# Two modulation rows summed over partitions from a rounded and a rest part, a quarter per unit of work

## The chip, the cores and the metric

One core of one Trainium2 chip runs the kernel. The metric is device time in microseconds of one execution; the median of several is given. An execution can also be profiled, and such a profile is what the rows below are from. The engines are TensorE (PE in the rows; its weight loads are PEld), VectorE (DVE), ScalarE (ACT), GpSimd (POOL) and SyncE, whose queue (SPq) issues the DMAs.

## The reference

Two transformer blocks over 256 tokens of width 2048 are computed in float32. The first is a mixer (pooling heads and a gated recurrence) and an MLP. The second is modulated by a vector c:

```python
silu_c = silu(c)
m_l = (silu_c @ ada_w + ada_b).reshape(1, 6, 2048)        # six modulation vectors
n_l = modulate(rmsnorm(h), m_l[0], m_l[1])                 # shift, scale
z = gelu(n_l @ w_in);  u, v = split(z)                     # 4096 each
s = einsum(w_s, rmsnorm(v) * g_v) + b_s                    # spatial mixing
h = h + m_l[2] * ((u * s) @ w_out)                         # first gate
n_l = modulate(rmsnorm(h), m_l[3], m_l[4])
h = h + m_l[5] * conv_ffn(n_l)                             # second gate
out = rmsnorm(h)
```

The change touches only how m_l[2] and m_l[5], the two gates, come into being.

## The kernel before

All large matrix products run on TensorE in three passes of rounded fp32 operands. A weight tile of 128x1024 float32, a **unit**, arrives in one of four slots (`raw`); ScalarE rounds it into `whi` (`split`, L642) and VectorE subtracts for the rest `wlo` (`split`, L1027). TensorE multiplies hi by hi, hi by lo and lo by hi (`token_unit`, L366). A **group** is eight units that sum into two PSUM banks, so 512 output columns for all 256 tokens. Every engine walks through the same list of groups with a function `body` (L651 on ScalarE, L1046 on VectorE) or `group` (L380 on TensorE). Step i of `body` for group j splits unit i of the group with an offset of four (the ring's length): ScalarE may write the slot of unit i + 4 only when TensorE has used unit i, and only when its raw weights have arrived. In the last step of a group, i = 7, an engine first evaluates the finished group (`evac`) and then splits. What else is to be done after a step stands in a function `after(i)` behind the split. Every engine works in program order.

The groups in question: G_AV to G_AV + 7 make the v half (their `evac` on ScalarE is `gelu_v`, L900: two gelus and two sums of squares). G_AU to G_AU + 3 make a part of u, G_AU + 4 to G_AU + 7 multiply by w_out (their `evac` on VectorE is `gated`, L1432), and G_AU + 8 to G_AU + 15 do the same for the other half.

The modulation vectors are made beside this by VectorE. Tiles of `ada_w` arrive in a ring of two (`aring`), and VectorE adds tile times c into `aacc` (L1043), 32 tiles for one vector, four per group (`ada_tile`, L62): after steps 1, 3, 5 and 7, but in the last of eight groups after steps 0 to 3. SyncE issues the tile's DMA in the same queue as the raw weights, where a tile waits until VectorE has used the one two before it (`ada`, L287). After the 32 tiles, `aacc` holds for each partition a part of the vector, and it has to be summed over the 128 partitions. For the first four vectors TensorE transposes. For the two gates it multiplies by a matrix of ones (`ada_row`, L440): four plain fp32 matmuls of 128x512, one per 512 columns, into the four banks `mis`, so that each partition gets the sum. They stand after unit 6 of group G_AV + 7 (L575) and after unit 6 of group G_AU + 7 (L609). VectorE then adds the bias (`gate_take`, L1066, called at L1452 and L1463): for the first gate after step 1 of group G_AU, for the second after step 7 of group G_AU + 7. GpSimd clears `aacc` after each sum (L1016), and VectorE waits for that before the next vector's first tile. The ones are written by VectorE at the start (L1263).

Of the kernel before, what the change touches and what calls it, by code (L numbers as in the profile page):

```python
# [4 lines left out]
F32 = mybir.dt.float32  # L5
F32R = mybir.dt.float32r
# [5 lines left out]
P = 128  # L12
# [57 lines left out]
def build(nc, xt, wstream, astream, cT, adab, gains, rows, gvrow, cwp, bsp, wsT, poolw, poolp, lbl, masks, corr,  # L70
          eye_in, out):
    ctx = ExitStack()
    with ctx:
# [4 lines left out]
        def region(size):  # L78
            o = at[0]
            at[0] += size  # L80
            assert at[0] <= base + SPAN, at[0] - base
            return o

        def place(name, offset, shape, dt=F32):
            return nc.alloc_sbuf_tensor_at(name, shape, dt, offset=offset)
# [19 lines left out]
        xn = place("xn", o_t, [P, 3, 2, T])  # L105
        t0 = place("t0", o_t + 2 * KB, [P, 2, NC])
        t1 = place("t1", o_t + 6 * KB, [P, 2, NC])
        gvb = place("gvb", o_t, [P, NC])
        wide = place("wide", o_vs, [P, 2 * NC])
        vs = place("vs", o_vs, [P, 2, NC])  # L110
# [47 lines left out]
        geff = place("geff", region(64), [P, KT])  # L158
        asum = place("asum", region(64), [P, KT])
        eye = place("eye", region(512), [P, P])  # L160
        ones = place("ones", region(512), [P, P])
        one = place("one", region(32), [P, 1])
        eps = place("eps", region(32), [P, 1])
        junk = place("junk", region(64), [P, 16])
# [42 lines left out]
        gate_ready = sem("gate_ready")  # L207
        ada_used = sem("ada_used")
        ada_sum = sem("ada_sum")
        ada_read = sem("ada_read")  # L210
        aacc_clear = sem("aacc_clear")
        y_ready = sem("y_ready")
# [137 lines left out]
        def _(pe):  # L350
# [86 lines left out]
                                      eye[:, :])  # L437
                mm.then_inc(ada_sum, 1)

            def ada_row(v):  # L440
                pe.wait_ge(ada_used, (v + 1) * ADA_PER_VEC)
                for c in range(4):
                    mm = pe.matmul(mis[c][:, :], ones[:, :], aacc[:, c * NC:(c + 1) * NC], start=True, stop=True)
                mm.then_inc(ada_sum, 2)

            def level(hf, l):
                i = l % 2
# [122 lines left out]
            for g in range(8):  # L570
                def between(u, g=g):
                    if g == 0:
                        entering(2)(u)
                    if g == 7 and u == 6:
                        ada_row(4)  # L575
                group(G_AV + g, xs, wait=normed(2), between=between)

            def spatial(g):
# [9 lines left out]
            for half in range(2):  # L588
                for p in range(4):
                    g = 4 * half + p  # L590

                    def between(u, p=p, g=g):
                        if u == 2 and p:
                            pe.wait_ge(hid_lo, 2 * (H_A + g - 1))
                            hidden_to_features(H_A + g - 1, 2)
                        if u == 4:
                            if not p:
                                pe.wait_ge(ada_read, 5 + half)
                            if not g:
                                pe.wait_ge(ws_arrived, 16 * 8)  # L600
                            spatial(g)
                    group(G_AU + 8 * half + p, xs, wait=normed(2), between=between)
                for g in range(4):
                    def between(u, g=g):
                        if g == 0 and u == 2:
                            pe.wait_ge(hid_lo, 2 * (H_A + 4 * half + 3))
                            hidden_to_features(H_A + 4 * half + 3, 2)
                        if half == 0 and g == 3 and u == 6:
                            ada_row(5)  # L609
                    group(G_AU + 8 * half + 4 + g, hs, wait=lambda u: (hid_lo, 2 * (H_A + 4 * half) + u + 1),  # L610
                          between=between)

# [10 lines left out]
        def _(act):  # L623
# [134 lines left out]
                ins.then_inc(mix_hi, 1)  # L758

            act.wait_ge(cst, 1)  # L760
            sqrt_table()
            for i in range(4):
                act.wait_ge(x_arrived[i], 16)
# [133 lines left out]
            split(first_unit(G_AV) + RING - 1)  # L897
            features(2, G_AV)

            def gelu_v(j, g):  # L900
                act.wait_ge(unit_used, evac_at(j))
                for b in range(2):
                    dst = vtok[:, b, g * NC:(g + 1) * NC]
                    act.activation(dst, bank[2 * (j % 2) + b][:, :], ACT.Gelu_apprx_tanh).then_inc(bank_free, 1)
                    act.wait_ge(bank_free, 2 * j + b + 1)
                    square_sum(t0[:, b, :], dst, ssv[:, b, g:g + 1])

            for g in range(8):
                body(G_AV + g, lambda: gelu_v(G_AV + g, g), done=RING if g == 0 else 0)
            act.activation(cell(), one[:, :], ACT.Copy).then_inc(ssv_ready, 1)  # L910
            act.wait_ge(var_v, 1)
            act.activation(rv[:, :], rv[:, :], ACT.Sqrt, bias=eps[:, :], scale=1.0 / AV).then_inc(sd_v, 1)
# [16 lines left out]
            for half in range(2):  # L929
                for p in range(4):  # L930
                    g = 4 * half + p
                    body(G_AU + 8 * half + p, lambda: gelu_u(G_AU + 8 * half + p, g),
                         after=lambda i: hidden_hi(H_A + g - 1, 4 * (p - 1), 2) if i == 3 and p else None)
                for g in range(4):
                    def after(i, g=g):
                        if i == 3 and g == 0:
                            hidden_hi(H_A + 4 * half + 3, 12, 2)
                        if half and g == 3 and i == 5:
                            sqrt_table()
                    body(G_AU + 8 * half + 4 + g, (lambda g=g: gated_squares(S_ATT, g, 0)) if half else None,  # L940
                         after=after, last=not (half and g == 3))
# [50 lines left out]
        @block.gpsimd  # L992
        def _(pool):
            def args(hf, l):
                i, m = l, LEVELS[l]
                n = 4 * T // (2 * m)
                if hf * 8 + l >= 2:
                    pool.wait_ge(h_ops, hf * 8 + l - 1)
                v = halves(bb[:, :], m)
                end = v[:, :, 0, m - 1:m].to_broadcast([P, n, m])  # L1000
                o = arg[:, i % 2, :, :].rearrange("p s (n m) -> p s n m", m=m)
                pool.tensor_tensor(o[:, 0], end, v[:, :, 0, :], ALU.subtract)
                if m == 128:
                    pool.tensor_copy(o[:, 1], v[:, :, 1, :]).then_inc(h_arg, 1)
                else:
                    pool.tensor_tensor(o[:, 1], v[:, :, 1, :], end, ALU.subtract).then_inc(h_arg, 1)

            for hf in range(2):
                pool.wait_ge(lg_sum, hf + 1)
                for l in range(len(LEVELS)):  # L1010
                    args(hf, l)
            pool.wait_ge(bank_free, 2 * G_MLP)
            pool.memset(aacc[:, :], 0.0).then_inc(aacc_clear, 1)
            for v in range(VECS - 1):
                pool.wait_ge(ada_sum, 2 * v + 2)
                pool.memset(aacc[:, :], 0.0).then_inc(aacc_clear, 1)  # L1016

        @block.vector
        def _(dve):
# [38 lines left out]
            def ada_take(v):  # L1058
# [4 lines left out]
                link(ins)  # L1063
                dve.tensor_tensor(mod[:, v, :], asum[:, :], ab[:, v, :], ALU.add).then_inc(ada_read, 1)

            def gate_take(v, gate, r):  # L1066
                dve.wait_ge(row_arrived[r], 16)
                dve.wait_ge(ada_sum, 2 * v + 2)
                for c in range(4):
                    o = gate[:, c * NC:(c + 1) * NC]  # L1070
                    ins = dve.tensor_tensor(o, mis[c][:, :], o, ALU.add)
                ins.then_inc(ada_read, 1)
# [187 lines left out]
                link(dve.tensor_tensor(lbt[:, :], lb2[:, 0, :], lbm[:, :], ALU.mult))  # L1260
                link(dve.tensor_scalar(oml[:, :], lbt[:, :], -1.0, 1.0, ALU.mult, ALU.add))

            dve.memset(ones[:, :], 1.0)  # L1263
            dve.memset(eps[:, :], EPS)
            dve.memset(one[:, :], 1.0).then_inc(cst, 1)
            dve.memset(kl[:, :, :], 0.0)
            dve.memset(ones128[:, :], 1.0)
            link(dve.memset(sc[:, :, :, :, :], 0.0))
            variance(S_X, 2)
            split(0)  # L1270
# [131 lines left out]
                     first=lambda i: split(first_unit(G_AV) + RING - 1) if i == 0 else None)  # L1402

            for g in range(8):
                body(G_AV + g, None, done=RING if g == 0 else 0)
            dve.wait_ge(ssv_ready, 1)
            dve.tensor_reduce(rv[:, :], ssv[:, :, :], AX.X, ALU.add).then_inc(var_v, 1)
            dve.wait_ge(sd_v, 1)
# [35 lines left out]
            for half in range(2):  # L1444
                for p in range(4):
                    g, j = 4 * half + p, G_AU + 8 * half + p

                    def after(i, p=p, g=g):
                        if i == 0:
                            scaled_v(g)  # L1450
                        if i == 1 and not g:
                            gate_take(4, gate2, ROW_GATE)  # L1452
                        if i == 3 and p:
                            hidden_lo(H_A + g - 1, 4 * (p - 1), 2)
                    body(j, lambda: spatial_gate(j, g), after=after)
                for g in range(4):
                    j = G_AU + 8 * half + 4 + g

                    def after(i, g=g):
                        if i == 3 and g == 0:  # L1460
                            hidden_lo(H_A + 4 * half + 3, 12, 2)
                        if half == 0 and g == 3 and i == 7:
                            gate_take(5, gate5, ROW_GATE2)  # L1463
                    body(j, lambda: gated(j, g, gate2, half), after=after, last=not (half and g == 3))
            dve.scalar_tensor_tensor(out=geff[:, :], in0=mod[:, 3, :], scalar=1.0, in1=gain[:, 3, :],
                                     op0=ALU.add, op1=ALU.mult)
# [154 lines left out]
```

## Time and profile before

| | us |
|---|---|
| median of 3 runs | 2468.22 (2468.14 to 2468.44) |
| profiled execution | 2465.83 |
| its span, first to last instruction | 2464.0 |
| TensorE busy in the span | 2401.7 (97%) |
| VectorE busy | 1633.9 (66%) |
| ScalarE busy | 1162.9 (47%) |
| GpSimd busy | 58.8 (2%) |

The mean granted clock of TensorE is 0.991 of its full speed. Busy time of TensorE is the union of its matmuls, which overlap in the records; the distance between the starts of two matmuls tells the rate. The shares are averages over the span and don't tell where an engine waits for another; that is read from timelines and from the chain of work that ended last.

### The profile page before, as it was taken

The page shows a single profiled execution, that of the slowest core. Times are in us where ns is not written, and L with a number is a line of the kernel's source. Part 1 is how long each engine was busy: PE and PEld are TensorE (multiplying, and loading weights), DVE is VectorE, ACT ScalarE, POOL GpSimd, SP SyncE. Part 2 cuts the span into 40 slices and gives each one's busy share as a digit, 9 for nine tenths or more (in the row PEclk, how much of TensorE's full clock was granted, in tenths as well). Part 3 has the DMA queues.
Part 4 walks back from the last instruction along what each step waited for, and adds up shares of the span by engine and source line. Part 5 has one row for each costly group of instructions (what it writes and reads, how often), then busy time and mean ns, then how long its engine had stood idle before and what let it go on. Part 6 is the DMA issues. An engine that isn't in the chain of part 4 may idle for free.

```text
span 2464.0 us, 33317 instructions
## 1 busy us (share of the span) xinstructions
PE 2401.7 (97%) x13408; PEld 2104.7 (85%) x13408; DVE 1633.9 (66%) x1872; ACT 1162.9 (47%) x1420; POOL 58.8 (2%) x42
## 2 busy tenths in 40 slices
PE   7999999999999999997999999999999999999997
PEld 7989787888888888886888888888999899989996
DVE  5884656777677677687666777555666566665665
ACT  6553445544544534546544443445545344444443
POOL 0330000000000000000000000000000000000000
PEclk9999999999999999999999999999999999999999
DMA  6435465888888888875987886564555655555554
GB/s 233 137 126 163 165 190 187 304 286 276 285 282 282 272 282 289 277 272 192 343 289 262 277 299 217 185 205 146 183 191 184 195 171 197 183 193 180 190 179 145
DMA packets 152200, 549.18 MB, mean 223 GB/s; under 512 B 17776, under 2 KB 19056, under 8 KB 151280
## 3 DMA queue, kind: packets, MB, share of 16 engines
q1 hardware_dynamic: 152048, 547.05, 65.6%
q8 instruction: 108, 1.77, 0.3%
q14 instruction: 44, 0.36, 0.0%
HBM read 544.89 MB, written 2.10 MB: 222 GB/s over the span
## 4 chain that ended last, share of the span: by engine, by line
PE 93%; DVE 3%; ACT 2%; issue 1%; DMA 0%; SPq 0%; POOL 0%; DVEq 0%; ACTq 0%
PE bank L375 21%; PE bank L376 21%; PE bank L377 21%; PE bank L361 9%; PE bank L362 9%; PE bank L363 9%; PE mis L459 1%; PE mis L429 1%; PE mis L406 1%; PE mis L584 1%; DVE wlo L1032 1%; ACT whi L649 0%; DMA raw<-wstream 0%; ACT wide L640 0%; PE mis L436 0%
## 5 line engine op out<-in xcount | busy, mean ns | idle before, releaser
L1032 DVE TENSOR_TENSOR wlo<-raw,whi 128x1024 fp32r<-128x1024 f32 x824 | 1002.0, 1224 | 722.7 <-ACT whi L649 719.9
L649 ACT ACTIVATE whi<-raw 128x1024 fp32r<-128x1024 f32 x824 | 864.8, 1058 | 1038.7 <-PE bank L377 700.6
L361 PE MATMUL bank<-xs,whi 128*128 128x256 f32 x1792 | 510.2, 285 | 1.5 <-issue 0.8
L362 PE MATMUL bank<-xs,whi 128*128 128x256 f32 x1792 | 508.1, 284 | 0.0
L363 PE MATMUL bank<-xs,wlo 128*128 128x256 f32 x1792 | 508.0, 283 | 0.0
L375 PE MATMUL bank<-whi,hs 128*128 128x512 f32 x1248 | 486.9, 390 | 0.0
L376 PE MATMUL bank<-whi,hs 128*128 128x512 f32 x1248 | 485.6, 389 | 0.0
L377 PE MATMUL bank<-wlo,hs 128*128 128x512 f32 x1248 | 485.6, 389 | 0.0
L375 PE MATMUL bank<-whi,xs 128*128 128x512 f32 x1152 | 455.7, 396 | 4.3 <-DVE wlo L1032 2.8
L377 PE MATMUL bank<-wlo,xs 128*128 128x512 f32 x1152 | 449.6, 390 | 0.0
L376 PE MATMUL bank<-whi,xs 128*128 128x512 f32 x1152 | 449.4, 390 | 0.0
L361 PEld LDWEIGHTS bank<-xs,whi 128*128 128x128 f32 x1792 | 345.1, 193 | 2.4 <-issue 1.2
L362 PEld LDWEIGHTS bank<-xs,whi 128*128 128x128 f32 x1792 | 345.2, 193 | 0.1
L363 PEld LDWEIGHTS bank<-xs,wlo 128*128 128x128 f32 x1792 | 345.0, 193 | 0.0
L377 PEld LDWEIGHTS bank<-wlo,hs 128*128 128x128 f32 x1248 | 234.3, 188 | 48.7
L375 PEld LDWEIGHTS bank<-whi,hs 128*128 128x128 f32 x1248 | 234.3, 188 | 48.5 <-issue 0.2
L376 PEld LDWEIGHTS bank<-whi,hs 128*128 128x128 f32 x1248 | 234.3, 188 | 48.2 <-issue 0.2
L375 PEld LDWEIGHTS bank<-whi,xs 128*128 128x128 f32 x1152 | 217.2, 189 | 50.1 <-issue 6.5
L377 PEld LDWEIGHTS bank<-wlo,xs 128*128 128x128 f32 x1152 | 216.8, 188 | 45.8
L376 PEld LDWEIGHTS bank<-whi,xs 128*128 128x128 f32 x1152 | 217.2, 189 | 43.8 <-issue 0.2
L1043 DVE SCALAR_TENSOR_TENSOR aacc<-aring,sc_c,aacc 128x1024 f32<-128x1024 f32 x192 | 245.5, 1279 | 1.6 <-DMA aring<-astream 1.3
L1481 DVE SCALAR_TENSOR_TENSOR zt<-bank,cw,zt 128x255 f32<-128x255 f32 x176 | 74.7, 476 | 1.6
(161 smaller groups left out, 988.9 us busy)
## 6 DMA issues: line engine op xcount, KB each, us to landing
raw<-wstream SPq DMA_DIRECT2D x824, 512.0 KB, 4.4
aring<-astream SPq DMA_DIRECT2D x192, 512.0 KB, 4.9
x<-xt SPq DMA_DIRECT2D x4, 512.0 KB, 6.6
gate<-rows SPq DMA_DIRECT2D x2, 1024.0 KB, 7.5
gvb<-gvrow SPq DMA_DIRECT2D x8, 256.0 KB, 5.2
out<-acc SPq DMA_DIRECT2D x2, 768.0 KB, 4.4
pw<-poolw SPq DMA_DIRECT2D x1, 1024.0 KB, 9.3
gmix<-rows SPq DMA_DIRECT2D x1, 1024.0 KB, 7.7
```

Source lines behind the costliest of these rows:

```text
L361: pe.matmul(o, whi[:, slot, c], h, start=st, stop=False, skip_group_check=True)
L362: pe.matmul(o, whi[:, slot, c], l, start=False, stop=False, skip_group_check=True)
L363: mm = pe.matmul(o, wlo[:, slot, c], h, start=False, stop=sp_, skip_group_check=True)
L375: pe.matmul(o, h, whi[:, slot, c], start=first and k == 0, stop=False)
L376: pe.matmul(o, l, whi[:, slot, c], start=False, stop=False)
L377: mm = pe.matmul(o, h, wlo[:, slot, c], start=False, stop=last and k == UK - 1)
L406: mm = pe.transpose(o, src, eye[:, :])
L429: mm = pe.transpose(mis[pair + m // 2][:, (m % 2) * T + b * P:(m % 2) * T + (b + 1) * P], t1[:, b, m * P:(m + 1) * P], eye[:, :])
L649: act.activation(whi[:, slot, :], raw[:, slot, :], ACT.Copy).then_inc(hi_ready, 1)
L1032: dve.tensor_tensor(wlo[:, slot, :], raw[:, slot, :], whi[:, slot, :].bitcast(F32), ALU.subtract).then_inc(lo_ready, 1)
L1043: dve.scalar_tensor_tensor(out=a, in0=aring[:, k % 2, :], scalar=sc_c[:, kt:kt + 1], in1=a, op0=ALU.mult, op1=ALU.add).then_inc(ada_used, 1)
L1481: ins = dve.scalar_tensor_tensor(out=o, in0=bank[2 * (j % 2) + b][:, s:s + T - 1], scalar=cw[:, tile:tile + 1, tap], in1=o, op0=ALU.mult, ...
```

## The change

For the two gates the part of each partition is now split in the same way as the weights: ScalarE rounds a quarter of `aacc` (512 columns) into `ahi`, VectorE subtracts for the rest `alo`, and TensorE multiplies the ones by both, two passes into the same bank. `ahi` and `alo` have one buffer each (where `t1` lies). A quarter is done per unit of work. ScalarE's and VectorE's parts stand after steps 4, 5, 6 and 7 of group G_AV + 7 (first gate) and of group G_AU + 7 (second gate). TensorE's stand after units 5, 6 and 7 of that group and after unit 0 of the group that follows it. ScalarE waits for quarter c - 1 to be summed before it writes quarter c. The second gate's `gate_take` moves to step 1 of group G_AU + 8. GpSimd's clear waits for four summed quarters. The matrix of ones becomes a rounded type and is written at the start by ScalarE, a copy of another matrix of ones that VectorE sets earlier than it did.

```diff
+        ahi = place("ahi", o_t + 6 * KB, [P, NC], F32R)
+        alo = place("alo", o_t + 8 * KB, [P, NC], F32R)
-        ones = place("ones", region(512), [P, P])
+        ones = place("ones", region(512), [P, P], F32R)
...
-            def ada_row(v):
-                pe.wait_ge(ada_used, (v + 1) * ADA_PER_VEC)
-                for c in range(4):
-                    mm = pe.matmul(mis[c][:, :], ones[:, :], aacc[:, c * NC:(c + 1) * NC], start=True, stop=True)
-                mm.then_inc(ada_sum, 2)
+            def ada_row(r, c):
+
+                pe.wait_ge(row_lo, 4 * r + c + 1)
+                pe.matmul(mis[c][:, :], ones[:, :], ahi[:, :], start=True, stop=False)
+                pe.matmul(mis[c][:, :], ones[:, :], alo[:, :], start=False, stop=True).then_inc(row_sum, 1)
...
-                    if g == 7 and u == 6:
-                        ada_row(4)
+                    if g == 7 and u > 4:
+                        ada_row(0, u - 5)
...
+                        if u == 0 and not p:
+                            ada_row(half, 3)
...
-                        if half == 0 and g == 3 and u == 6:
-                            ada_row(5)
+                        if half == 0 and g == 3 and u > 4:
+                            ada_row(1, u - 5)
...
+            act.activation(ones[:, :], ones128[:, :], ACT.Copy).then_inc(one_ready, 1)
             sqrt_table()
...
+            def row_part(r, c):
+                act.wait_ge(ada_used, (5 + r) * ADA_PER_VEC)
+                if c:
+                    act.wait_ge(row_sum, 4 * r + c)
+                act.activation(ahi[:, :], aacc[:, c * NC:(c + 1) * NC], ACT.Copy).then_inc(row_hi, 1)
...
-                body(G_AV + g, lambda: gelu_v(G_AV + g, g), done=RING if g == 0 else 0)
+                body(G_AV + g, lambda: gelu_v(G_AV + g, g), done=RING if g == 0 else 0,
+                     after=lambda i: row_part(0, i - 4) if g == 7 and i > 3 else None)
...
+                        if half == 0 and g == 3 and i > 3:
+                            row_part(1, i - 4)
...
-                pool.wait_ge(ada_sum, 2 * v + 2)
+                if v < 4:
+                    pool.wait_ge(ada_sum, 2 * v + 2)
+                else:
+                    pool.wait_ge(row_sum, 4)
...
+            def row_rest(r, c):
+                dve.wait_ge(row_hi, 4 * r + c + 1)
+                dve.tensor_tensor(alo[:, :], aacc[:, c * NC:(c + 1) * NC], ahi[:, :].bitcast(F32), ALU.subtract
+                                  ).then_inc(row_lo, 1)
...
-                dve.wait_ge(ada_sum, 2 * v + 2)
+                dve.wait_ge(row_sum, 4 * (v - 3))
...
-                body(G_AV + g, None, done=RING if g == 0 else 0)
+                body(G_AV + g, None, done=RING if g == 0 else 0,
+                     after=lambda i: row_rest(0, i - 4) if g == 7 and i > 3 else None)
...
+                        if i == 1 and half and not p:
+                            gate_take(5, gate5, ROW_GATE2)
...
-                        if half == 0 and g == 3 and i == 7:
-                            gate_take(5, gate5, ROW_GATE2)
+                        if half == 0 and g == 3 and i > 3:
+                            row_rest(1, i - 4)
```

## Rows read from the trace of the kernel before

**Rows 1.** The page: the chain of work that ended last, shares by engine.

```profile
PE 93%; DVE 3%; ACT 2%; issue 1%; DMA 0%; SPq 0%; POOL 0%; DVEq 0%; ACTq 0%
```

**Rows 2.** Busy us (count): PE, PEld, DVE, ACT, POOL; clock, DMA share, GB/s.

```profile
1310.00:1330.00 20.00, 20.00 (x82) 15.22 (x81) 11.35 (x13) 11.29 (x16) 1.81 (x1) 1.00 0.70 243
```

**Rows 3.** TensorE's timeline, end of G_AV+7: start, us, engine, line, operation.

```profile
1310.00 0.39 PE L375 MATMUL bank<-whi,xs 128*128 128x512 f32 x1
...
1312.73 3.60 PE L443 MATMUL mis<-aacc,ones 128*128 128x512 f32 x8
...
1316.39 0.39 PE L376 MATMUL bank<-whi,xs 128*128 128x512 f32 x1
...
1318.93 0.39 PE L375 MATMUL bank<-whi,xs 128*128 128x512 f32 x1
```

**Rows 4.** Timeline of ScalarE there; in brackets the idle time before and its releaser.

```profile
1305.60 1.06 ACT L649 ACTIVATE whi<-raw 128x1024 fp32r<-128x1024 f32 x1 [5.15 <-DMA raw<-wstream]
...
1311.35 1.06 ACT L649 ACTIVATE whi<-raw 128x1024 fp32r<-128x1024 f32 x1 [2.17 <-DMA raw<-wstream]
...
1319.13 0.60 ACT L904 ACTIVATE vtok<-bank 128x512 f32<-128x512 f32 x1 [3.24 <-PE bank L377]
...
1321.63 1.05 ACT L649 ACTIVATE whi<-raw 128x1024 fp32r<-128x1024 f32 x1
```

**Rows 5.** Timeline of SyncE's queue there (issues merged, with the waits between them).

```profile
1305.65 0.33 SPq L290 DMA_DIRECT2D aring<-astream  x1
1306.02 9.26 SPq L284 DMA_DIRECT2D raw<-wstream  x6
```

**Rows 6.** Timeline of VectorE there.

```profile
1310.35 1.28 DVE L1043 SCALAR_TENSOR_TENSOR aacc<-aring,sc_c,aacc 128x1024 f32<-128x1024 f32 x1
1312.44 2.48 DVE L1032 TENSOR_TENSOR wlo<-raw,whi 128x1024 fp32r<-128x1024 f32 x2 [0.81 <-ACT whi L649]
...
1322.71 1.23 DVE L1032 TENSOR_TENSOR wlo<-raw,whi 128x1024 fp32r<-128x1024 f32 x1 [5.57 <-ACT whi L649]
```

**Rows 7.** Groups of instructions by form: busy us, mean ns of one, idle before.

```profile
L1102 DVE TENSOR_TENSOR xs<-t,xs 128x512 fp32r<-128x512 f32 x32 | 21.8, 691 | 31.0 <-ACT xs L695 30.9
...
L695 ACT ACTIVATE xs<-t 128x512 fp32r<-128x512 f32 x32 | 19.7, 629 | 0.1
```

**Rows 8.** Timeline at the end of group G_AU + 7: TensorE, ScalarE and VectorE.

```profile
1498.43 0.39 PE L375 MATMUL bank<-whi,hs 128*128 128x512 f32 x1
...
1499.03 1.06 ACT L649 ACTIVATE whi<-raw 128x1024 fp32r<-128x1024 f32 x1 [2.55 <-DMA raw<-wstream]
...
1500.13 2.52 DVE L1032 TENSOR_TENSOR wlo<-raw,whi 128x1024 fp32r<-128x1024 f32 x2 [1.07 <-ACT whi L649]
...
1507.36 0.39 PE L375 MATMUL bank<-whi,xs 128*128 128x512 f32 x1
...
1509.96 1.22 DVE L1032 TENSOR_TENSOR wlo<-raw,whi 128x1024 fp32r<-128x1024 f32 x1
```

**Rows 9.** Timeline of TensorE: three of its waits elsewhere.

```profile
86.63 2.06 PE L454 MATMUL mis<-qe,kl 128*128 128x128 f32 x8 [1.93 <-DVE qe L1155]
...
318.06 1.09 PE L501 MATMUL mis<-eye,oo 128*128 128x128 f32 x8 [1.22 <-DVE oo L1237]
...
397.01 2.54 PE L406 MATMUL mis<-eye,x 128*128 128x128 f32 x12 [4.36 <-DVE x L1096]
```

**Rows 10.** Busy time and granted clock behind these waits (columns as in rows 2).

```profile
86.60:90.00 3.40, 3.37 (x16) 3.37 (x17) 3.40 (x3) 0.86 (x1) 3.35 (x2) 0.51 0.37 110
...
318.00:322.00 4.00, 3.94 (x22) 3.38 (x22) 3.41 (x4) 0.33 (x1) 0.00 (x0) 1.00 0.75 250
...
397.00:404.00 7.00, 6.33 (x21) 5.20 (x22) 5.04 (x7) 3.56 (x8) 0.00 (x0) 0.52 0.27 87
```

**Rows 11.** Timeline of ScalarE at the start of the span.

```profile
0.74 1.28 ACT L662 ACT_TABLE_LOAD   x1 [0.74 <-PEq L1612]
...
5.25 1.06 ACT L640 ACTIVATE t<-x 128x1024 f32<-128x1024 f32 x1 [3.01 <-DMA x<-xt]
```

More of the change, by code:

```diff
@@ L209, in build @@
         ada_sum = sem("ada_sum")
+        one_ready = sem("one_ready")
+        row_hi = sem("row_hi")
+        row_lo = sem("row_lo")
+        row_sum = sem("row_sum")
         ada_read = sem("ada_read")
@@ L1261, in bounds @@
                 link(dve.tensor_scalar(oml[:, :], lbt[:, :], -1.0, 1.0, ALU.mult, ALU.add))
-            dve.memset(ones[:, :], 1.0)
+            dve.memset(ones128[:, :], 1.0)
             dve.memset(eps[:, :], EPS)
@@ L1266, in _ @@
             dve.memset(kl[:, :, :], 0.0)
-            dve.memset(ones128[:, :], 1.0)
             link(dve.memset(sc[:, :, :, :, :], 0.0))
```

## Prediction

> **What bounds the kernel now.** I read the chain that ended last first: 93% of it is TensorE [rows 1]. Then busy time around the first of the two places that the change touches: in 1310 to 1330 us TensorE is busy for 20.00 of 20.00 us at clock 1.00, VectorE for 11.35 and ScalarE for 11.29 [rows 2]. So a microsecond less on TensorE is a microsecond gained there, work added to the other two is free as long as TensorE doesn't wait for it, and each wait of TensorE for them is paid in full, since every later stage starts from what TensorE delivered. The busy shares don't answer when the helpers come to their new work. For that I read the timelines of all queues at the end of both groups.
>
> What the reader is to see there is a lag. TensorE finishes unit 5 of the last group of the v half at 1310.00, where its next unit starts [rows 3]. ScalarE, which splits weights four units ahead, ought to split its fifth piece (i = 4) when unit 4 is done, about 1307.3. It does so at 1311.35, after a wait for the raw weights [rows 4]. The reason is in SyncE's queue: in this group the four modulation tiles come at steps 0 to 3, each DMA of one waits for VectorE to finish an earlier tile, and the raw weights are queued behind it (issue at 1306.02, right behind the tile of 1305.65) [rows 5]. Today this lag costs nothing: the ring holds three more units of split weights, and the row sum needs only the tiles, whose last ends at 1310.35 + 1.28 = 1311.63 [rows 6], before TensorE comes to it at 1312.73 [rows 3].
>
> **The passes on TensorE.** Each of the four plain fp32 matmuls of a gate shows as two records, eight in one line of the timeline; they overlap, so what counts is the pitch. Eight passes of one gate run from 1312.73 until the next unit's first pass, one pitch (0.23) before 1316.39, so 3.43 us, 0.429 each [rows 3]. A pass of rounded operands is priced from the unit before: twelve take 1312.73 - 1310.00 = 2.73, 0.227 each [rows 3]. The new sum has 4 quarters of two passes, 8 x 0.227 = 1.82. Removed minus added: 1.61 per gate, 3.22 for both. This is all that the change can gain.
>
> **The new waits.** Each quarter now needs a rounded copy by ScalarE (128x512, 629 ns as in the nearest row) and a subtraction by VectorE (691 ns) [rows 7], and both stand in program order behind the split of step i, quarter c behind i = 4 + c. TensorE wants quarter 0 after unit 5, 1 after unit 6, 2 after unit 7, and 3 after the first unit of the next group. Four steps of one kind, for the first gate:
>
> Quarter 0. VectorE starts the rest of piece i = 4 at 1312.44; two of these take 2.48, so one 1.24 [rows 6]. ScalarE's rounding runs beside it (1311.35 + 1.06 + 0.63 = 1313.04). The subtraction then ends at 1312.44 + 1.24 + 0.69 = 1314.37. TensorE was ready at 1310.00: it waits **4.37 us**. Behind it on TensorE stand units 6 and 7, whose weights are long there.
>
> Quarter 1. By now the helpers are ahead: piece i = 5 is split during that wait, and the single buffer is free once quarter 0 is summed. Rounding and subtraction (1.3 us) end inside unit 6 (2.73). No wait.
>
> Quarter 2. The raw weights are there by then, so ScalarE starts some 0.2 after unit 6; VectorE follows 1.1 later (1499.03 to 1500.13) [rows 8], then 1.24 and 0.69: 3.2 in sum. TensorE needs it after quarter 1 and unit 7, 0.45 + 2.73 = 3.18. A tie; I take nothing.
>
> Quarter 3. Step 7 of ScalarE begins with the gelu of the finished group, which can't start before unit 7 is done (1318.93, where the next group starts [rows 3]; gelu at 1319.13 and the split only at 1321.63 [rows 4]); VectorE's rest starts at 1322.71 [rows 6]. Add 1.23 and 0.69: 1324.63, or 5.70 after the end of unit 7. TensorE wants it 0.45 + 2.73 = 3.18 after that end. It waits **2.52 us**.
>
> For the second gate the same reading. Quarter 0: unit 5 ends at 1498.43, VectorE's pair starts at 1500.13 (2.52 for two) after ScalarE's late split at 1499.03, so 1500.13 + 1.26 + 0.69 = 1502.08, a wait of **3.65**. Quarter 3: VectorE first has the gated sum of the finished group, its rest starts at 1509.96, + 1.22 + 0.69 = 1511.87, which is 4.51 after unit 7's end at 1507.36; minus 3.18 is **1.33** [rows 8].
>
> The waits add 4.37 + 2.52 + 3.65 + 1.33 = 11.87. With 3.22 gained, **+8.65 us** at an unchanged clock.
>
> **The clock.** A wait of TensorE has a second price in this trace. After idle times of 1.93 and 4.36 us the granted clock stood at 0.51 for 3.4 us and at 0.52 for 7.0 us, the lower of its two levels (1.2 instead of 2.4 GHz), and after 1.22 us idle it stayed at 1.00 [rows 9, 10]. Three of the four new waits (4.37, 2.52, 3.65) are longer than 1.93, one (1.33) is near 1.22. Half speed for 3.4 us costs 1.7 us, for 7.0 us 3.5. I take 1.7, since after the new waits dense passes follow, as in the first case and unlike the second, which goes on with transposes and a further wait. Three times 1.7 is 5.1; bounds 0 and 3 x 3.5 = 10.5. The Trainium skill (TensorE: Matmul & The Clock Gate, section "HAM oscillation — how this bites in real kernels") describes the same: matmuls that follow a long wait for operands start again at the low clock, and each such wait pays this anew. By that rule the time is the forecast below; without it, the first rival. The trace agrees for the idle times of 1.93 and 4.36 us; no row shows it for a row sum.
>
> **What is hidden.** The ones are now written by ScalarE at the start: one copy of 128 columns, at most 0.63 (the price of 512 columns), and if it needs a table load of its own 1.28 more, before a wait for x of 3.01 [rows 7, 11]; so 0, and up to 1.9 if that cover were gone. POOL's clear of the sums now comes after quarter 3 instead of after the old sum; its next reader is VectorE's tile behind unit 1 of the next group, a unit (2.73) later: 0. The second gate's take (four additions, about 0.69 each by the same shape [rows 7]) moves from the end of one group to step 1 of the next; the next reader of these banks on TensorE comes three units, 8.2 us, after that unit, and 0.2 + 1.1 + 1.24 + 2.8 = 5.3 is enough: 0. ScalarE's and VectorE's later splits stand behind the new waits, but the ring covers three units, and TensorE is the one that is late. No DMA is moved or added.
>
> **The sum.** 8.65 + 5.1 = +13.75. The profiled execution, 2465.83 us, would become 2479.6; the median of the runs lies 2.4 above it, 2468.22, and becomes **2482.0**. A measurement of this kernel tells about 0.2% (4.9 us) from no change.
>
> **The rivals.**
> - The waits come, the clock holds: 2468.22 + 8.65 = 2476.9. For it: the wait of 1.22. Against it: the 1.93. 14%.
> - The waits come and each of the three long ones is followed by 7.0 us at half clock: + 8.65 + 10.5, 2487.4. 8%.
> - Not slower: the raw weights arrive in time in the changed run, so that quarter 0 is worked on as soon as unit 4 is done. Then it is ready 0.26 + 1.1 + 1.24 + 0.69 = 3.29 after unit 4, against a unit of 2.73, and waits 0.56 in each gate; quarter 3 is as above. 2 x 0.56 + 2.52 + 1.33 - 3.22 = +1.75, with one fall of the clock +3.45: 2470.0 to 2471.7. It decides from the point where the raw weights land 4 us earlier than read above; against it stands that nothing ahead of this place in SyncE's queue is changed. 8%.
> - No quarter is waited for, because the copies run earlier than program order suggests: 2468.22 - 3.22 = 2465.0. The order behind the gelu speaks against it. 5%.
> - The change doesn't do what it says: a pass of the sum keeps 0.429. Then 3.22 more than forecast, 2485.2. 3%.
>
> **How the numbers follow.** Forecast 62%, 2482.0. Slower by over 0.2% are the forecast, the first two rivals and the last: 87%. The two that avoid the early wait lie within 0.2%: 11%, with 2% left for more than 4.9 us gained. The range takes in the clock's bounds with some play at both ends: 2474 to 2489.
>
> **What would show it.** In the changed profile: waits of TensorE before four of the eight quarters, released by VectorE's subtraction, near 4.4, 2.5, 3.6 and 1.3 us; pairs of passes at 0.227 pitch; a clock near 0.5 behind the long waits; nothing new at the start. I am wrong if TensorE's waits stay as they were, if the first is well under 4 us (the lag of the raw weights then isn't fixed), or if the clock stays at 1.00.

## Result, and the profile after

| | before | after |
|---|---|---|
| median of the runs, us | 2468.22 (2468.14 to 2470.05) | 2479.59 (2479.24 to 2481.13) |
| ratio after to before | | 1.0049, 95% interval 1.0038 to 1.0060 |
| profiled execution, us | 2465.83 | 2479.24 |
| its span, us | 2464.0 | 2477.5 |

The changed kernel is slower, by 11.4 us in the medians and by 13.4 us between the two profiled executions. The forecast was 13.75 more and 2482.0; the range of 2474 to 2489 holds the time.

TensorE still sets the end. Two rows of the page and of the waits of TensorE (releaser, total us, times, longest us) say where the time went:

```profile
PE 92%; DVE 3%; ACT 2%; DMA 1%; issue 1%; SPq 0%; POOL 0%; DVEq 0%; ACTq 0%
```

```profile
PE mis L449 <- DVE alo L1089: 10.1, 4, 4.2
...
PE mis L412 <- DVE x L1122: 4.4, 1, 4.4
```

The first line answers to [rows 1]: one point less on TensorE, one more on a DMA, that of the raw weights. Of TensorE's waits, the one on `alo` (L1089, VectorE's subtraction) is new, four times and 10.1 us in all; the next shown, on x, is as long as before [rows 9].

The timeline of TensorE at the end of group G_AV + 7, which answers to [rows 3] (start, us, engine, line, operation, idle time before and its releaser):

```profile
1309.58 0.39 PE L383 MATMUL bank<-wlo,xs 128*128 128x512 f32 x1
1314.18 0.79 PE L449 MATMUL mis<-ahi,ones 128*128 128x512 f32 x1 [4.21 <-DVE alo L1089]
1314.77 0.63 PE L450 MATMUL mis<-alo,ones 128*128 128x512 f32 x1
...
1319.69 0.40 PE L449 MATMUL mis<-ahi,ones 128*128 128x512 f32 x1
1319.93 0.40 PE L450 MATMUL mis<-alo,ones 128*128 128x512 f32 x1
...
1326.02 0.39 PE L383 MATMUL bank<-wlo,xs 128*128 128x512 f32 x1
1328.59 0.50 PE L449 MATMUL mis<-ahi,ones 128*128 128x512 f32 x1 [2.18 <-DVE alo L1089]
```

Unit 5's last pass starts at 1309.58, so TensorE was ready for the first quarter at 1309.81; the quarter came at 1314.18. The second (1319.69) and the third quarter came without a wait, the fourth 2.18 late. (The bracket counts from the end of the record before, 0.39 long, while the next pass could have started after 0.23; each wait costs 0.16 more than its bracket: 4.37 and 2.34.)

ScalarE and VectorE there, in answer to [rows 4] and [rows 6]:

```profile
1311.21 1.06 ACT L657 ACTIVATE whi<-raw 128x1024 fp32r<-128x1024 f32 x1 [2.39 <-DMA raw<-wstream]
1312.17 0.61 ACT L913 ACTIVATE ahi<-aacc 128x512 fp32r<-128x512 f32 x1
...
1312.30 1.23 DVE L1053 TENSOR_TENSOR wlo<-raw,whi 128x1024 fp32r<-128x1024 f32 x1 [1.03 <-ACT whi L657]
1313.44 0.68 DVE L1089 TENSOR_TENSOR alo<-aacc,ahi 128x512 fp32r<-128x512 f32 x1
...
1323.13 0.60 ACT L919 ACTIVATE vtok<-bank 128x512 f32<-128x512 f32 x1 [1.61 <-PE bank L383]
...
1325.63 1.04 ACT L657 ACTIVATE whi<-raw 128x1024 fp32r<-128x1024 f32 x1
1326.58 0.61 ACT L913 ACTIVATE ahi<-aacc 128x512 fp32r<-128x512 f32 x1
...
1327.85 0.68 DVE L1089 TENSOR_TENSOR alo<-aacc,ahi 128x512 fp32r<-128x512 f32 x1
```

The split of piece i = 4 again waits for raw weights (2.39 us) and starts at 1311.21; rounding and subtraction follow it, and the quarter is done at 1314.12. The last quarter's rounding (1326.58) stands behind two gelus, their squares and a split.

The same at the end of group G_AU + 7, in answer to [rows 8]:

```profile
1507.02 0.39 PE L383 MATMUL bank<-wlo,hs 128*128 128x512 f32 x1
...
1507.17 1.06 ACT L657 ACTIVATE whi<-raw 128x1024 fp32r<-128x1024 f32 x1 [2.47 <-DMA raw<-wstream]
...
1509.40 0.69 DVE L1089 TENSOR_TENSOR alo<-aacc,ahi 128x512 fp32r<-128x512 f32 x1
...
1510.14 0.80 PE L449 MATMUL mis<-ahi,ones 128*128 128x512 f32 x1 [2.74 <-DVE alo L1089]
...
1522.68 0.50 PE L449 MATMUL mis<-ahi,ones 128*128 128x512 f32 x1 [0.96 <-DVE alo L1089]
```

And the granted clock behind the four waits, in answer to [rows 10] (stretch; busy us and count of PE, PEld, DVE, ACT, POOL; clock; DMA share; GB/s):

```profile
1314.20:1319.00 4.80, 4.80 (x12) 3.77 (x12) 1.75 (x2) 0.63 (x1) 0.00 (x0) 0.51 0.84 290
...
1328.50:1332.50 4.00, 3.91 (x10) 3.11 (x11) 2.79 (x6) 1.33 (x3) 1.80 (x1) 0.58 0.73 262
...
1510.00:1513.50 3.50, 3.36 (x8) 2.69 (x9) 1.91 (x3) 0.63 (x1) 0.00 (x0) 0.51 0.70 236
...
1522.70:1526.00 3.30, 3.30 (x15) 2.73 (x16) 2.55 (x3) 0.17 (x1) 0.00 (x0) 1.00 0.49 159
```

Behind three of them the clock is at its lower level, behind the shortest it isn't.

### The profile page after: what moved, and what is told of

It reads as the page before. It is cut to its first block, busy times and chain, and to the rows that moved or that the text cites. A ratio compares the mean times of both kernels' runs of the same rounds, so it can differ in the third digit from the quotient of the medians.

```text
span 2477.5 us, 33340 instructions
## 1 busy us (share of the span) xinstructions
PE 2405.2 (97%) x13408; PEld 2108.1 (85%) x13408; DVE 1639.0 (66%) x1879; ACT 1168.5 (47%) x1430; POOL 58.7 (2%) x42
## 4 chain that ended last, share of the span: by engine, by line
PE 92%; DVE 3%; ACT 2%; DMA 1%; issue 1%; SPq 0%; POOL 0%; DVEq 0%; ACTq 0%
PE bank L381 21%; PE bank L382 21%; PE bank L383 21%; PE bank L367 9%; PE bank L368 9%; PE bank L369 9%; PE mis L465 1%; DMA raw<-wstream 1%; PE mis L435 1%; PE mis L412 1%; DVE wlo L1053 1%; ACT whi L657 1%; PE mis L590 1%; ACT wide L648 0%; DVE aacc L1064 0%
```

## Experiments

The theory to be tested: all that is lost is TensorE's waiting for quarters that come late, for two separate reasons (raw weights late before the first quarter, the evaluation of the finished group ahead of the last), and the clock that falls behind these waits; the passes themselves are a gain of 3.2 us. Each experiment changes one part of the changed kernel, except the control. The kernel before is measured beside them on the same chip, median 2467.13 for the first four and 2467.39 for the others.

### The passes alone (e1_passes_alone)

```diff
-                pe.wait_ge(row_lo, 4 * r + c + 1)
-                pe.matmul(mis[c][:, :], ones[:, :], ahi[:, :], start=True, stop=False)
-                pe.matmul(mis[c][:, :], ones[:, :], alo[:, :], start=False, stop=True).then_inc(row_sum, 1)
+                if c == 0:
+                    pe.wait_ge(one_ready, 1)
+                if c == 3:
+                    pe.wait_ge(ada_used, (5 + r) * ADA_PER_VEC)
+                pe.matmul(mis[c][:, :], ones[:, :], xs[:, c, :], start=True, stop=False)
+                pe.matmul(mis[c][:, :], ones[:, :], xs[:, c, :], start=False, stop=True).then_inc(row_sum, 1)
...
```

(and the calls of `row_part` and `row_rest` are left out)

> Left out: the rounded and rest parts of the sums; TensorE's two passes per quarter run on the normalised input instead, so the two gates get other numbers. Same shapes, same places, no wait. Theory that all of the loss is waiting (with the clock that falls behind a wait): 3.2 us faster than the kernel before, about 2465, no new idle time on TensorE, pitch 0.227 in the passes. Rival, the passes or their place between the units cost more than the old ones: slower than before by some part of the 11.4 us.

Measured: 2463.1 us, ratio 0.9983 (0.9974 to 0.9992), 4.0 below the kernel before. Two pairs of passes in TensorE's timeline:

```profile
1311.37 0.40 PE L452 MATMUL mis<-xs,ones 128*128 128x512 f32 x1
1311.61 0.40 PE L453 MATMUL mis<-xs,ones 128*128 128x512 f32 x1
...
1314.62 0.40 PE L452 MATMUL mis<-xs,ones 128*128 128x512 f32 x1
1314.86 0.40 PE L453 MATMUL mis<-xs,ones 128*128 128x512 f32 x1
```

No pair waits, and from one to the next are 3.25 us: a unit and a pair. So the 3.2 us are there: the 4.0 have an interval of 2.0 to 6.4 us, and 3.2 lies in it. Neither the type of the passes nor their place costs anything that shows. The rival that the passes cost more falls.

### The waits filled with passes (e2_filled_waits)

```diff
             def ada_row(r, c):
 
+                for n in range({(0, 0): 17, (0, 3): 8, (1, 0): 10, (1, 3): 3}.get((r, c), 0)):
+                    if n == 0:
+                        pe.wait_ge(one_ready, 1)
+                    pe.matmul(mis[3][:, :], ones[:, :], xs[:, n % KT, :], start=True, stop=True)
                 pe.wait_ge(row_lo, 4 * r + c + 1)
```

> The changed kernel, with 17, 8, 10 and 3 passes more on TensorE ahead of the four quarters that it waits for (results overwritten), so that it is busy for most of each wait (3.9 of 4.4, 1.8 of 2.3, 2.3 of 2.9, 0.7 of 1.1 us). The quarters come no earlier. Theory that the idle time lowers the clock: the granted clock stays at 1.00 in both places, and the time falls by about 5.6 us against the changed kernel, to about 2474. Rival, that the clock falls for another reason than idle time, such as the ones passes or the burst of helpers' work: the clock falls to 0.5 behind the quarters as before, about 2479.6 or more.

Measured: 2475.25 us, ratio 1.0034 (1.0022 to 1.0047). With 38 passes added, the changed kernel stands 8.1 us above the kernel before, where it stood 11.4 above it: 3.3 us less in the medians, where 5.6 were expected. The intervals of the two ratios overlap (1.0022 to 1.0047 and 1.0038 to 1.0060), so the times alone would not settle it; the clock does. TensorE's timeline and the windows behind the quarters (columns as above):

```profile
1311.07 4.12 PE L451 MATMUL mis<-xs,ones 128*128 128x512 f32 x17
1315.22 0.50 PE L453 MATMUL mis<-ahi,ones 128*128 128x512 f32 x1
```

```profile
1311.00:1319.00 8.00, 7.97 (x34) 6.16 (x34) 5.04 (x6) 3.38 (x5) 0.00 (x0) 1.00 0.81 298
1327.00:1331.00 4.00, 3.67 (x17) 2.98 (x17) 2.78 (x6) 1.69 (x4) 1.82 (x1) 1.00 0.75 262
1507.00:1512.00 5.00, 4.84 (x21) 4.00 (x22) 2.12 (x4) 1.92 (x3) 0.00 (x0) 1.00 0.65 218
```

The quarter still comes late (TensorE is ready at 1311.07; its subtraction ends at 1315.16, when the 17 passes are done), but the clock is 1.00 in all three windows where it was 0.51, 0.58 and 0.51. So it is the idle time of TensorE that lowers the clock here, and not the sums. Between the spans of the two profiled executions lie 6.4 us (2477.5 and 2471.1); that of this kernel is the second fastest of its six.

### TensorE takes each quarter one unit later (e3_one_unit_later)

```diff
-                    if g == 7 and u > 4:
-                        ada_row(0, u - 5)
+                    if g == 7 and u > 5:
+                        ada_row(0, u - 6)
...
-                        if u == 0 and not p:
-                            ada_row(half, 3)
+                        if u < 2 and not p:
+                            ada_row(half, 2 + u)
...
-                        if half == 0 and g == 3 and u > 4:
-                            ada_row(1, u - 5)
+                        if half == 0 and g == 3 and u > 5:
+                            ada_row(1, u - 6)
```

> TensorE takes every quarter one unit (2.73 us) later, ScalarE's and VectorE's parts stand where they stood. Theory that a quarter is late by a fixed time against TensorE's order: waits of about 4.4 - 2.7 = 1.6 and 2.9 - 2.7 = 0.2 remain before the first quarters, none before the last; with 3.2 gained about 2467, and up to 1.7 more if the clock falls behind the 1.6. Rival, the one buffer ties ScalarE to TensorE, so that a later take only makes the next quarter later: waits of about 10 us in sum again, about 2478.

Measured: 2467.06 us, ratio 0.9999 (0.9990 to 1.0008). One wait for a quarter is left in the whole execution:

```profile
1317.49 0.51 PE L449 MATMUL mis<-ahi,ones 128*128 128x512 f32 x1 [1.45 <-DVE alo L1089]
```

Its clock stays at 1.00. A unit of lead (2.73) takes 4.21 down to 1.45, and the other three to nothing. So a quarter's lateness does not travel with TensorE's order, though there is only one buffer. The gain of 3.2 minus this wait is still 1.6 us, which these runs can't tell from no change.

### The tiles a group earlier (e4_tiles_early)

```diff
-    at = (0, 1, 2, 3) if (j - G_MLP) % 8 == 7 else (1, 3, 5, 7)
-    return (j - G_MLP) * ADA_PER_GROUP + at.index(i) if i in at else None
+    v, g = (j - G_MLP) // 8, (j - G_MLP) % 8
+    at = (0, 1, 2, 3) if g == 7 else (1, 3, 5, 7)
+    first = (j - G_MLP) * ADA_PER_GROUP
+    if v >= 4 and g > 2:
+        at = (0, 2, 3, 5, 6) if g < 7 else ()
+        first += g - 3
+    return first + at.index(i) if i in at else None
```

> The changed kernel, but the last eight tiles of the two gates' modulation vectors are spread over earlier groups (five tiles in groups 3 to 6 of the eight, none in the last), so no tile stands in SyncE's queue ahead of raw weights in the group of the sum. Theory that the raw weights' lag makes the first quarters late: their waits shrink from 4.4 and 2.9 to about 0.5 each; the waits of the last quarters stay (2.3 and 1.1) with one fall of the clock; about 3 us above the kernel before, 2471. Rival, the split, rounding and subtraction behind unit 4 are too long in themselves: waits and time as in the changed kernel, 2479.6.

Measured: 2470.55 us, ratio 1.0013 (1.0003 to 1.0022). ScalarE's fifth split of the group and TensorE's first and last quarters:

```profile
1313.33 1.06 ACT L662 ACTIVATE whi<-raw 128x1024 fp32r<-128x1024 f32 x1 [1.66 <-PE bank L388]
...
1316.31 0.51 PE L454 MATMUL mis<-ahi,ones 128*128 128x512 f32 x1 [0.35 <-DVE alo L1094]
...
1328.52 0.50 PE L454 MATMUL mis<-ahi,ones 128*128 128x512 f32 x1 [2.18 <-DVE alo L1094]
```

The split now waits for TensorE's unit 4 and not for a DMA, and the first quarter comes 0.35 late instead of 4.21 (the second gate's 0.35 too, instead of 2.74). The last one is as late as it was. So the tiles in the group of the sum make the first quarters late, and the last one's wait has another cause.

By which way the tiles do it is not separated by this run. Two rows of the changed kernel, VectorE's last tile of the first gate and a window while the group ran (columns as above):

```profile
1309.99 1.28 DVE L1064 SCALAR_TENSOR_TENSOR aacc<-aring,sc_c,aacc 128x1024 f32<-128x1024 f32 x1
...
1306.00:1310.00 4.00, 3.97 (x18) 2.96 (x16) 3.37 (x4) 1.06 (x1) 0.00 (x0) 1.00 1.01 393
```

What ends last before the rounding there is the split that waits for raw weights, as the theory says. But the last tile itself ends at 1311.27, 1.46 after TensorE is ready, and with rounding and subtraction behind it (0.61 and 0.68) the quarter would by estimate have been some 2.7 late even with the raw weights there, unless the tile came earlier too; and the DMA engines are busy throughout (share 1.01), so the tiles' bytes may delay the weights as well as their place in the queue does. Moving the tiles takes all three away together.

The time is 3.4 us above the kernel before (0.7 to 5.4 by the interval). The waits left, 4.5 counted from when TensorE was ready, less the gain of 3.2 make 1.3, and the clock did not fall behind any of the four; the other 2 us are not explained.

### The last quarter ahead of the evaluation (e7_last_quarter_first)

```diff
+                def evac(g=g):
+                    if g == 7:
+                        row_part(0, 3)
+                    gelu_v(G_AV + g, g)
-                body(G_AV + g, lambda: gelu_v(G_AV + g, g), done=RING if g == 0 else 0,
-                     after=lambda i: row_part(0, i - 4) if g == 7 and i > 3 else None)
+                body(G_AV + g, evac, done=RING if g == 0 else 0,
+                     after=lambda i: row_part(0, i - 4) if g == 7 and 3 < i < 7 else None)
...
```

(the same on VectorE, and for the second gate)

> The changed kernel, but in step 7 the parts of the last quarter stand ahead of the evaluation of the finished group and ahead of the split, on ScalarE and on VectorE. Theory that the last quarters are late only because they queue behind that work: their waits (2.3 and 1.1 us) vanish, those of the first quarters (4.4 and 2.9) stay; 3.5 us less than the changed kernel, 5.1 if the clock no longer falls there: 2474.5 to 2476. Rival, what is pushed back (gelu, gated sum, split) makes TensorE wait instead: waits for split weights or for a free bank, no gain, 2479.6.

Measured: 2474.32 us, ratio 1.0030 (1.0020 to 1.0040). TensorE's first and last quarter of the first gate, and the first of the second:

```profile
1315.80 0.79 PE L449 MATMUL mis<-ahi,ones 128*128 128x512 f32 x1 [3.96 <-DVE alo L1094]
...
1327.93 0.40 PE L449 MATMUL mis<-ahi,ones 128*128 128x512 f32 x1
...
1507.93 0.50 PE L449 MATMUL mis<-ahi,ones 128*128 128x512 f32 x1 [2.48 <-DVE alo L1094]
```

The last quarter no longer waits (nor does the second gate's, at 1519.38), and nothing that was pushed back behind it makes TensorE wait; the first ones wait nearly as they did (3.96 and 2.48 instead of 4.21 and 2.74). The order within step 7 was the whole cause of the last quarters' waits.

### Control: the kernel before with its tiles earlier (e6_before_tiles_early)

Only `ada_tile` is changed, as in e4_tiles_early.

> The kernel before with nothing but the gates' tiles spread over earlier groups. Control for the two runs that move them: theory, the tiles' places cost nothing by themselves: within 0.1% of the kernel before. Rival, five tiles per group make raw weights late there: TensorE waits for split weights, slower than before by the sum of these waits.

Measured: 2467.00 us, ratio 0.9997 (0.9987 to 1.0006). Moving the tiles costs and gives nothing by itself.

### Tiles and parts early (e5_tiles_and_parts_early)

```diff
-                    if g == 7 and u > 4:
-                        ada_row(0, u - 5)
+                    if g == 7 and 2 < u < 7:
+                        ada_row(0, u - 3)
...
-                        if u == 0 and not p:
-                            ada_row(half, 3)
...
-                     after=lambda i: row_part(0, i - 4) if g == 7 and i > 3 else None)
+                     after=lambda i: row_part(0, i - 1) if g == 7 and 0 < i < 5 else None)
...
```

(with `ada_tile` as in e4_tiles_early; `row_rest` and the second gate moved alike)

> Rounded sums as in the changed kernel, the gates' tiles done a group earlier, ScalarE's and VectorE's parts behind steps 1 to 4 of the group of the sum, TensorE's passes behind units 3 to 6: two units of lead, and no quarter behind the evaluation of the finished group. Theory that lead is all that is missing: no wait of TensorE for a quarter, clock at 1.00, and the 3.2 us of cheaper passes remain: 3 us (0.13%) below the kernel before. Rival, the single buffer holds ScalarE back, so that weight splits come late: waits of TensorE for split weights appear, as fast as before or slower.

Measured: 2464.08 us, ratio 0.9989 (0.9980 to 0.9998), 3.3 below the kernel before. TensorE in both places:

```profile
1300.00:1330.00 30.00, 30.00 (x133) 24.61 (x132) 17.26 (x20) 17.10 (x24) 1.81 (x1) 1.00 0.57 194
1488.00:1510.00 22.00, 22.00 (x97) 17.99 (x96) 13.81 (x16) 9.67 (x12) 0.00 (x0) 1.00 0.57 192
```

It is busy throughout at full clock. In the medians this kernel beats both: the cheaper passes, with the parts where the helpers have time for them. Its gain over the kernel before is 0.11% by the ratio (0.13% in the medians), near the limit of what can be measured here; the interval excludes no change by little.

## Why the prediction was right

**The passes.** 3.22 us were to be gained; the passes alone gave 4.0 in the medians, and the version without waits 3.3.

**The waits.** Forecast 4.37, 2.52, 3.65 and 1.33; measured, counted from the moment TensorE was ready, 4.37, 2.34, 2.89 and 1.12, in sum 10.72 instead of 11.87. Both kinds of wait were named, and for each the run that takes the named cause away takes the wait away, or all but 0.35 of it: moving the tiles for the first quarters, the order of step 7 for the last ones. That the tiles act through late raw weights alone, as the prediction has it, is not shown (e4_tiles_early). Two sizes were off. The second gate's first quarter came 0.7 us less late, because the raw weights lagged less in this execution: ScalarE split at 1507.17, just before unit 5 was done (1507.25), while before it was 0.6 after it [rows 8]. So this lag is no fixed amount: in e7_last_quarter_first, which leaves these steps alone, the two brackets are 3.96 and 2.48. And the last quarters' waits were 0.2 shorter. About 0.1 of that is because I added full durations (1.23) where the next instruction on VectorE starts after 1.14 (1326.71 for the split, 1327.85 for the subtraction); the rest is because TensorE asked later, 3.31 and 3.36 after the end of unit 7 instead of 3.18. The third quarter was the tie that it was taken for: in the first gate its subtraction ended at 1322.87 and TensorE was ready at 1322.94, so it cost next to nothing.

**The clock.** Three falls at 1.7 each were forecast, 5.1. The three windows give 4.80 x 0.49, 4.00 x 0.42 and 3.50 x 0.49, so 2.35 + 1.68 + 1.72 = 5.75, and filling the waits with work took the falls away. That there were exactly three is in part luck: a wait of 2.18 at the same place in e4_tiles_early was not followed by a fall (last section), so the wait of 2.18 here might have cost nothing more either. The Trainium skill's rule (TensorE: Matmul & The Clock Gate, section "HAM oscillation — how this bites in real kernels"), that matmuls behind a long wait start at the low clock and each such wait pays anew, agrees with these three rows; it speaks of long waits, and the 2.18 us of e4_tiles_early is a wait behind which these runs do not show it.

**What was hidden.** At the start ScalarE's copy took its own table load, and x is still the later one: ScalarE idles before x's first square for 1.40 us where it was 3.01 [rows 11], and the square starts at 5.25 as before:

```profile
5.25 1.06 ACT L648 ACTIVATE t<-x 128x1024 f32<-128x1024 f32 x1 [1.40 <-DMA x<-xt]
```

POOL's later clear and the moved `gate_take` put no wait on TensorE.

**The sum.** 10.72 + 5.75 - 3.22 = 13.25, against a forecast of 13.75 and 13.4 between the profiled executions. That it comes so near is helped by two errors of opposite sign: the waits were 1.15 less than forecast, the clock cost 0.65 more. The medians lie only 11.4 apart. The profiled execution before is at the low end of its kernel (2465.83, where the 27 runs beside the first experiments reach from 2465.83 to 2471.19), that of after likewise the lowest of its five; the 2 us between the two differences are of the size of that spread. Their cause stays open.

The rivals fell one by one: the clock didn't hold, it didn't stay low for 7.0 us (4.8 at most), the raw weights weren't in time, the quarters weren't early, and a pass did fall to 0.23. The third of them was priced too low: it has the quarter 0.56 late once raw weights are in time, but the sum also needs the last tile, which ended at 1311.63 [rows 6]; with rounding and subtraction that is 2.95 after 1310.00, unless the tile comes earlier too.

## What to carry to other kernels

Before a sum is split over helpers, compare the time at which each helper can deliver with the time at which the bounding engine asks, step by step in their program orders: a saving of 3 us was lost to 11 us of waits and 6 us of lower clock, because the parts stood behind late tiles and weights and behind the evaluation of a finished group. Helpers that are idle half of the time can still be late at that very place. If the bounding engine is TensorE, reckon with a second price of a wait of some microseconds in the clock: here three of four waits had one, of about 2 us each. The cure here was lead, two units of it, together with tiles moved out of the group of the sum; one unit of lead alone and the tiles alone each left a wait, and two units alone were not tried.

## What I had not expected of the hardware

Two waits of the same length had different ends. The wait of 2.18 before the last quarter left the clock low in the changed kernel (0.58 in 1328.5 to 1332.5), and in the run with early tiles a wait of 2.18 at the same place didn't:

```profile
1328.50:1332.00 3.50, 3.48 (x15) 2.91 (x16) 2.28 (x5) 1.26 (x3) 1.81 (x1) 1.00 0.85 298
```

So the length of one wait alone doesn't decide whether the clock falls; what else does was not tried. Behind the first quarters' waits of 3.96 and 2.48 in e7_last_quarter_first it did fall:

```profile
1315.80:1320.50 4.70, 4.70 (x11) 3.73 (x12) 1.77 (x2) 0.63 (x1) 0.00 (x0) 0.50 0.84 284
1507.90:1511.50 3.60, 3.57 (x10) 2.84 (x11) 1.80 (x2) 0.63 (x1) 0.00 (x0) 0.58 0.79 245
```

And more work on TensorE didn't slow the kernel: with 38 passes whose results nobody reads, the clock stayed up, and the medians were some 3 us lower (6.4 between the profiled executions), though not clear of the intervals.
